# A bias table is written out 128-fold straight from the on-chip buffer by SyncE's queue, instead of in two steps over HBM

## The chip, the cores and the metric

The program runs on one core of a Trainium2 chip. A core has a matrix engine (PE, TensorE), a vector engine (DVE, VectorE), an activation engine (ACT, ScalarE), a general engine (POOL, GpSimd) and a sync engine (SP, SyncE) that here issues nearly all DMAs. Each engine runs its own list of instructions in order and waits on semaphores that others raise. DMAs are issued by an engine and carried out by 16 DMA engines. The metric is the device time of one execution in microseconds (us), the median of three runs.

## The reference

The program computes two transformer layers in float32 on 512 tokens of width 1024. Layer 0 has two kinds of attention side by side (a latent attention, "MLA", with rotary position, and a block-wise one, "MoBA", with a learned bias by distance); layer 1 has stick-breaking attention; both have a gated feed-forward part. What matters here is the bias, which is used by the MoBA half of layer 0 alone:

```python
bias_t = rel_bias.T                                  # [8 heads, 32 buckets]
rel_own = qpos[:, None] - (own * MOBA_BLOCK + offs)[None, :]
bias_own = jnp.transpose(rel_bias[t5_bucket(rel_own)], (2, 0, 1)).astype(jnp.float32)
l_own = jnp.einsum('bhqd,bhnd->bhqn', q_c, k_own).astype(jnp.float32) * scale + bias_own
```

and, for the latent half, whose weights the steps below speak of:

```python
q = jnp.einsum('bsr,rhd->bhsd', rmsnorm(c_q, q_norm_g), w_uq.reshape(...))
kv = jnp.einsum('bsr,rhd->bhsd', rmsnorm(c_kv, kv_norm_g), w_ukv.reshape(...))
```

## The kernel before, in words

Every weight comes in *chunks* of up to 512 KB. SP loads chunk c into one of three raw buffers (`load`, L328, and for the `w_ukv` chunks L1551) and may do so once the buffer's last chunk has been split. ACT rounds the raw chunk to its high part (`split_hi`, L358), DVE subtracts to get the low part (`split_lo`, L365), and PE uses both in three matmuls (L370 to L372). So the order of a chunk is: SP's DMA lands, ACT, DVE, PE. Chunks 0 to 5 are the first columns of `ab_w_in` (the six input tiles of the latent half); chunk 6 is the first `w_uq` chunk (288 KB), chunk 7 the first `w_ukv` chunk (four DMAs of 64 KB), chunk 8 the next `w_uq`, and so on.

The bias by distance is made early. PE multiplies the 33 x 8 bias table with a one-hot matrix (L1916, L1917) into two banks; DVE copies the product (L1779, L1780) to `brow`, which is `logits[0:8, 0, 0:640]`: 8 partitions (one for each head) of 640 floats (2560 bytes) each, in a buffer that the attention's first scores will overwrite. Then:

- SP waits for the copy (`brow_sb`) and writes the 20 KB to `bias_rows` in HBM (L1536, semaphore `brow_out`). Behind this DMA in SP's list stand the rotary tables `cos_sin` (L1541) and the weight loads of chunk 6 and all later chunks.
- ACT waits for `brow_out` and issues a copy inside HBM, `bias_by_distance` from `bias_rows` (L1690, semaphore `skew_out`). It reads each of the 8 rows 128 times: 1024 rows of 2560 bytes, 2.62 MB.
- POOL waits for `skew_out` and loads each head's bias skewed, 128 x 512 floats, from `bias_by_distance` (L1616), when the MoBA heads come up.
- DVE waits for `brow_out` before it writes the first scores over `brow` (`scores_dve(0)`, L1143, the instruction is L1152).

Order of the work is written out by hand in the blocks of each engine. Around the change, ACT's list is: the roundings of the latent tiles 0 to 3, `split_hi` of chunk 6, the statistics, latent tile 4, `split_hi` of chunk 7, (before: the HBM copy of the bias), the next statistics. DVE's is: tiles 0 to 3, `split_lo` of chunk 6, tile 4 with the reciprocal and diagonal of the `c_q` statistics, `split_lo` of chunk 7, tile 5, then the first MLA items. PE projects the six input tiles, spreads the statistics (L403), and then does the MLA items, the first of which needs chunk 6.

Of the kernel before, what the change touches and what calls it, by code (L numbers as in the profile page):

```python
# [26 lines left out]
F32 = mybir.dt.float32  # L27
# [5 lines left out]
P = 128  # L33
# [98 lines left out]
def bass_hybrid_two_layers(nc, x, mix_pre_g, mix_post_g, ffn_pre_g, ffn_post_g, ab_w_in,  # L132
# [2 lines left out]
    onehot_d = nc.inline_tensor(bucket_onehot(), name="bucket_onehot").ap()  # L135
    rope_d = nc.inline_tensor(rope_tables(), name="rope_tables").ap()
    bias_t = nc.dram_tensor("bias_by_distance", [8, P, 640], F32, kind="Internal")
    bias_row = nc.dram_tensor("bias_rows", [8, 640], F32, kind="Internal")

    groups = layer0_items()  # L140
    items = [it for g in groups for it in g]
# [23 lines left out]
    with ctx:  # L165
        def sem(name):
            return ctx.enter_context(nc.semaphore(name))
# [91 lines left out]
        brow = logits[0:8, 0, 0:640]  # L259
# [30 lines left out]
        in_scaled = sem("latent_scaled")  # L290
        lat_hi, lat_ready = sem("latent_hi"), sem("latent_ready")
        brow_mm, brow_sb, brow_out = sem("bias_rows_mm"), sem("bias_rows_sbuf"), sem("bias_rows_dram")
        skew_out = sem("bias_copies_dram")
        bias_in = [sem(f"bias_in{n}") for n in range(2)]
        pj_mm, pj_read, pj_hi, pj_lo = sem("proj_product"), sem("proj_bank_read"), sem("proj_hi"), sem("proj_lo")
        rp_sw, rp_cos, rp_sin, rp_done = sem("rope_swapped"), sem("rope_cos"), sem("rope_sin"), sem("rope_done")
# [31 lines left out]
        def load(sp, c, src, kt, cols, stride=None):  # L328

            if c.c0 >= NSLOT:  # L330
                sp.wait_ge(w_lo, c.n - NSLOT + 1)
            stride = stride or cols
            dst = raw[:, c.slot, 0:kt * stride].rearrange("p (k n) -> p k n", k=kt)[:, :, 0:cols]
            sp.dma_start(dst, src.rearrange("(k p) n -> p k n", p=P)).then_inc(raw_in[c.slot], 16)
# [1187 lines left out]
        @block.sync  # L1522
        def _(sp):
            def load_in(n):
                at, cols = IN_TILES[n]
                load(sp, Chunk(CH_IN + n), ab_w_in[0][:, at:at + cols], KD, cols, P)
            load_in(0)
            for t in range(TT):
                sp.dma_start(xt[:, t, :], x[0, t * P:(t + 1) * P, :]).then_inc(x_in[t], 16)
            load_in(1)  # L1530
            sp.dma_start(hot[:, :], onehot_d).then_inc(bias_in_sbuf, 16)
            sp.dma_start(rb[0:NBUCKET, :], rel_bias).then_inc(bias_in_sbuf, 16)
            for n in range(2, len(IN_TILES)):
                load_in(n)
            sp.wait_ge(brow_sb, 1)
            sp.dma_start(bias_row.ap(), brow).then_inc(brow_out, 16)  # L1536

            sp.wait_ge(brow_mm, 1)
            sp.wait_ge(h_ready, KD)
            sp.wait_ge(ssx_ready, TT)  # L1540
            sp.dma_start(cs[ROPE_ROWS, :, :], rope_d.rearrange("a r t -> r a t")).then_inc(tables_in, 16)  # L1541
            for p in range(MLA_PAIRS):
                load(sp, Chunk(CH_MLA + 2 * p), mla_w_uq[0][:, 2 * p * MLA_QH:2 * (p + 1) * MLA_QH], KQ, 2 * MLA_QH)

                c = Chunk(CH_MLA + 2 * p + 1)
                sp.wait_ge(w_lo, c.n - NSLOT + 1)
                for kv in range(2):
                    for h in range(2):
                        at = (2 * p + h) * 2 * HD + kv * HD
                        dst = raw[:, c.slot, kv * KKV * P:(kv + 1) * KKV * P].rearrange("p (k h n) -> p k h n", k=KKV, h=2)  # L1550
                        sp.dma_start(dst[:, :, h, :], mla_w_ukv[0][:, at:at + HD].rearrange("(k p) n -> p k n", p=P))\  # L1551
                            .then_inc(ukv_in[p % 2] if 2 * kv + h < 3 else raw_in[c.slot], 16)
            for m in range(MOBA_PAIRS):
                for j in range(3):
                    load(sp, Chunk(CH_MOBA + 3 * m + j),
                         ab_w_in[0][:, O3 + 512 * j + P * m:O3 + 512 * j + P * (m + 1)], KD, P)
            out_sp(sp, CH_OUT0, ab_w_out[0])
            gu_sp(sp, CH_GU0, ffn_w_gate_up[0])
            dn_sp(sp, CH_DN0, ffn_w_down[0])
            with sp.Fori(0, SB_PAIRS) as p:  # L1560
                for j in range(3):
                    load(sp, sb_chunk(p, j), sb_w_qkv[0][:, bass.ds(p * P + D * j, P)], KD, P)
            out_sp(sp, CH_OUT1, sb_w_out[0])
            gu_sp(sp, CH_GU1, ffn_w_gate_up[1])
            last_sp(sp, ffn_w_down[1])
            for t in range(TT):
                sp.wait_ge(y_even, t + 1)
                sp.wait_ge(y_odd, t + 1)
                sp.dma_start(out[0, t * P:(t + 1) * P, :], two_banks(y_tok, t)).then_inc(y_out, 16)
            sp.wait_ge(y_out, 16 * TT)  # L1570
            sp.wait_ge(brow_out, 16)

        @block.gpsimd
        def _(pool):

            nc.gpsimd.memset(ones[:, :], 1.0).then_inc(tri_ready, 1)
            pool.wait_ge(tri_ready, 1)
            nc.gpsimd.memset(eps_t[:, :], EPS).then_inc(tri_ready, 1)
            pool.wait_ge(tri_ready, 2)
            nc.gpsimd.memset(rb[NBUCKET:NBUCKET + 1, :], NEG).then_inc(tri_ready, 1)  # L1580
            pool.wait_ge(tri_ready, 3)
            nc.gpsimd.affine_select(out=ident[:, :], in_=ones[:, :], compare_op=ALU.is_equal, fill=0.0, base=0,
                                    pattern=[[-1, P]], channel_multiplier=1).then_inc(consts_ready, 1)
            nc.gpsimd.affine_select(out=tri_f[:, :], in_=ones[:, :], compare_op=ALU.is_ge, fill=0.0, base=0,
                                    pattern=[[-1, P]], channel_multiplier=1).then_inc(consts_ready, 1)

            pool.wait_ge(consts_ready, 2)
            for v in (vh, vl):
                nc.gpsimd.memset(v[:, :, :, HD:2 * HD].bitcast(F32), 0.0)

            pool.wait_ge(h_ready, KD)
            pool.wait_ge(ssx_ready, TT)
            pool.wait_ge(brow_mm, 1)
            nc.gpsimd.memset(cmask[:, :], 0.0).then_inc(v0_ready, 1)
            pool.wait_ge(v0_ready, 1)
            nc.gpsimd.affine_select(out=cmask[:, :], in_=cmask[:, :], compare_op=ALU.is_ge, fill=NEG, base=T - P,
                                    pattern=[[-1, T]], channel_multiplier=1).then_inc(v0_ready, 1)
            for n in (1, 2):
                add_squares(pool, n, N_CQ)
            add_squares(pool, 1, N_CKV)  # L1600
            pool.wait_ge(tables_in, 16)
            pool.wait_ge(sq_added, AD0[N_CKV + 1])
            rope_rows_pool(pool, tf[:, 1, :], 0, (in_scaled, 6))
            for it in items[0:8]:
                item_pool(pool, it)

            def load_bias(m):

                if m == 0:
                    pool.wait_ge(skew_out, 16)  # L1610
                if m >= 2:
                    pool.wait_ge(sc_read, 2 * MLA_PAIRS + m - 1)
                else:
                    pool.wait_ge(sc_done, 3 * 2 * MLA_PAIRS)
                skewed = bass.AP(tensor=bias_t, offset=640 * P * m + P - 1, ap=[[640 - 1, P], [1, T]])
                pool.dma_start(bias[:, m % 2, :], skewed)\  # L1616
                    .then_inc(bias_in[m % 2], 16)

            for hh in range(NH0):
                for it in slots_of_step(hh):  # L1620
                    item_pool(pool, it)
                if hh == 2 * MLA_PAIRS - 3:
                    load_bias(0)
                    load_bias(1)
                elif 2 * MLA_PAIRS - 3 < hh < NH0 - 4:
                    load_bias(hh - 2 * MLA_PAIRS + 4)
            pool.wait_ge(rp_done, 2 * MLA_PAIRS + 1)
            f_adds(pool, 0, N_POST_A0)
            res_pool(pool, 0)
            gu_pool(pool, 0)  # L1630
            f_adds(pool, 1, N_POST_F0)
            res_pool(pool, 1)

            for v in sv:
                ins = nc.gpsimd.memset(v[:, :, :, HD:2 * HD].bitcast(F32), 0.0)
            ins.then_inc(v1_ready, 1)

            def pair(pool, p, par, first=False, last=False):
                w_pool(pool, p, 0)
                w_pool(pool, p, 1)  # L1640
            sb_turns(pool, pair)
            f_adds(pool, 2, N_POST_A1)
            res_pool(pool, 2)
            gu_pool(pool, 1)
            last_pool(pool)

        @block.scalar
        def _(act):
# [25 lines left out]
            for n in range(len(IN_TILES)):  # L1674
# [4 lines left out]
                hi, _, m = lat_dst[n]  # L1679
# [6 lines left out]
                act.activation(hi[:, m, :], tf[:, n % 2, :], ACT.Copy,  # L1686
                               scale=gains[:, lat_gain[n]:lat_gain[n] + 1]).then_inc(lat_hi, 1)
                square(act, tf[:, n % 2, :], first, k)
            act.wait_ge(brow_out, 16)
            act.dma_start(bias_t.ap(), bias_row.ap().unsqueeze(1).to_broadcast([8, P, 640])).then_inc(skew_out, 16)  # L1690
            stat_act(act, N_CKV, 6, KVL)
            act.wait_ge(rp_done, 1)
            for b in range(3):
# [324 lines left out]
```

## Time and profile before

| | |
|---|---|
| median of 3 runs | 1437.26 us (1435.15 to 1437.42) |
| the profiled execution's own time | 1435.15 us |
| its span, first to last instruction | 1433.1 us |
| PE busy | 1364.2 us, 95% of the span |
| DVE, ACT, POOL busy | 51%, 37%, 17% |
| mean granted TensorE clock | 0.969 |
| DMA | 112.08 MB, 78 GB/s on average |

Times in all rows are microseconds from the span's start, unless marked ns. "DMA share" is the mean busy share of the 16 DMA engines; a share of 0.50 can be eight engines busy all the time. "PEclk" is the granted TensorE clock, 1.00 being 2.4 GHz and 0.50 being 1.2 GHz. SPq, ACTq and POOLq rows are the issuing of a DMA by that engine, not the transfer.

### The profile page before, as it was taken

To read this page: it belongs to the slowest core of one execution; us is meant where nothing else is said; L and a number is where in the kernel's file an instruction comes from. 1 tells how busy PE (TensorE), PEld (TensorE's weight loads), DVE (VectorE), ACT (ScalarE), POOL (GpSimd) and SP (SyncE) were. 2 spreads that over 40 slices of the span, in tenths; PEclk is the share of its full clock that TensorE was granted. 3 is DMA by queue.
4 is the path that set the end of the run, shared out by engine and by line. 5 is a ranking of instruction groups with operands and counts; after the bars stand their busy time and mean duration, and the time that the engine had idled before them with its cause. 6 is when DMAs were issued, how large, how long until landed. Compare 5 with 4: busy or idle time off the path is not lost.

```text
span 1433.1 us, 16882 instructions
## 1 busy us (share of the span) xinstructions
PE 1364.2 (95%) x6255; PEld 1105.4 (77%) x6255; DVE 728.1 (51%) x925; ACT 528.0 (37%) x796; POOL 238.9 (17%) x156
## 2 busy tenths in 40 slices
PE   7888999989999999999889999999979999999997
PEld 5666888866888888888667888888758888888886
DVE  4777555437545544322466565665375454453223
ACT  4466665544332232222343443332443223223112
POOL 0334000023111111000211112222221111110001
PEclk9989999998999999999897999999989999999999
DMA  5311332131333333333121111111313333332231
GB/s 153 111 47 36 81 81 70 34 103 45 112 94 102 88 102 89 92 99 94 53 59 30 58 46 44 44 44 44 92 43 102 101 89 102 90 115 88 89 103 59
DMA packets 187213, 112.08 MB, mean 78 GB/s; under 512 B 8944, under 2 KB 181557, under 8 KB 187166
## 3 DMA queue, kind: packets, MB, share of 16 engines
q1 hardware_dynamic: 185356, 106.68, 25.6%
q0 software_dynamic: 640, 2.10, 0.5%
q10 hardware_dynamic: 1170, 2.66, 0.5%
q8 instruction: 32, 0.52, 0.2%
q14 instruction: 15, 0.12, 0.0%
HBM read 109.30 MB, written 4.74 MB: 80 GB/s over the span
## 4 chain that ended last, share of the span: by engine, by line
PE 86%; DVE 6%; ACT 3%; POOL 2%; issue 2%; DMA 0%; POOLq 0%; DVEq 0%; ACTq 0%; SPq 0%
PE banks L370 27%; PE banks L372 26%; PE banks L371 26%; PE banks L1380 3%; POOL residual L606 1%; DVE w_lo L365 1%; PE banks L1190 1%; PE banks L1330 1%; DVE tf L571 1%; PE banks L403 1%; ACT u_hi L594 1%; ACT probsT_hi L1198 0%; DVE logits L1152 0%; PE banks L1903 0%; PE banks L391 0%
## 5 line engine op out<-in xcount | busy, mean ns | idle before, releaser
L365 DVE TENSOR_TENSOR w_lo<-w_raw,w_hi 128x1024 fp32r<-128x1024 f32 (+2 forms) x200 | 298.1, 1493 | 298.3 <-ACT w_hi L358 298.0
L370 PE MATMUL banks<-u_hi,w_hi 128*128 128x512 f32 x1040 | 417.3, 401 | 26.2 <-DVE u_lo L560 22.5
L372 PE MATMUL banks<-u_hi,w_lo 128*128 128x512 f32 x1040 | 410.5, 395 | 0.0
L371 PE MATMUL banks<-u_lo,w_hi 128*128 128x512 f32 x1040 | 410.5, 395 | 0.0
L358 ACT ACTIVATE w_hi<-w_raw 128x1024 fp32r<-128x1024 f32 (+2 forms) x200 | 206.1, 1031 | 248.6 <-PE banks L372 248.6
L370 PEld LDWEIGHTS banks<-u_hi,w_hi 128*128 128x128 f32 x1040 | 198.6, 191 | 78.0 <-DVE u_lo L560 18.5
L372 PEld LDWEIGHTS banks<-u_hi,w_lo 128*128 128x128 f32 x1040 | 198.3, 191 | 42.8
L371 PEld LDWEIGHTS banks<-u_lo,w_hi 128*128 128x128 f32 x1040 | 198.9, 191 | 40.9 <-issue 1.0
L693 POOL TENSOR_TENSOR up<-up,gate 128x512 f32<-128x512 f32 x44 | 72.6, 1649 | 400.8 <-DVE up L717 364.1
L677 ACT ACTIVATE gate<-gate 128x512 f32<-128x512 f32 x44 | 27.8, 632 | 215.0 <-DVE gate L713 215.0
L1400 POOL TENSOR_TENSOR stick_lo<-stick,stick_hi 128x1280 fp32r<-128x1280 f32 x16 | 56.6, 3537 | 223.5 <-DVE stick_hi L1396 223.5
L370 PE MATMUL banks<-w_hi,hidden_hi 128*128 128x512 f32 x176 | 70.3, 399 | 0.4 <-ACT h_tokens L861 0.3
L370 PE MATMUL banks<-hidden_hi,w_hi 128*128 128x512 f32 x176 | 69.8, 396 | 0.0
L371 PE MATMUL banks<-hidden_lo,w_hi 128*128 128x512 f32 x176 | 69.8, 396 | 0.0
L372 PE MATMUL banks<-hidden_hi,w_lo 128*128 128x512 f32 x176 | 69.8, 396 | 0.0
L372 PE MATMUL banks<-w_hi,hidden_lo 128*128 128x512 f32 x176 | 69.4, 395 | 0.0
L371 PE MATMUL banks<-w_lo,hidden_hi 128*128 128x512 f32 x176 | 69.0, 392 | 0.0
L717 DVE TENSOR_TENSOR up<-banks,r_pre 128x512 f32<-128x512 f32 x44 | 30.4, 690 | 71.3 <-PE banks L372 71.3
L713 DVE TENSOR_TENSOR gate<-banks,r_pre 128x512 f32<-128x512 f32 x44 | 30.4, 690 | 71.1 <-PE banks L372 71.1
L510 POOL TENSOR_TENSOR sq_sum<-sq_sum,sq_tile 128x512 f32<-128x512 f32 x18 | 23.3, 1297 | 191.9 <-ACT block_out L500 191.9
L1163 ACT ACTIVATE logits<-logits,neg_max 128x512 f32<-128x512 f32 (+1 forms) x64 | 35.2, 551 | 38.6 <-DVE neg_max L1156 38.6
L1340 ACT ACTIVATE softplus<-banks 128x1280 f32<-128x1280 f32 x16 | 19.8, 1240 | 70.9 <-PE banks L1330 70.9
(235 smaller groups left out, 1980.8 us busy)
## 6 DMA issues: line engine op xcount, KB each, us to landing
w_raw<-in_ffn_w_gate_up_dram SPq DMA_DIRECT2D x88, 512.0 KB, 3.7
w_raw<-in_ffn_w_down_dram SPq DMA_DIRECT2D x30, 512.0 KB, 3.6
w_raw<-in_sb_w_qkv_dram SPq DMA_DIRECT2D x24, 512.0 KB, 3.8
w_raw<-in_ab_w_in_dram SPq DMA_DIRECT2D x17, 512.0 KB, 3.9
w_raw<-in_ffn_w_down_dram SPq DMA_DIRECT2D x16, 448.0 KB, 3.6
w_raw<-in_ab_w_out_dram SPq DMA_DIRECT2D x8, 512.0 KB, 3.8
w_raw<-in_sb_w_out_dram SPq DMA_DIRECT2D x8, 512.0 KB, 4.5
bias_by_distance<-bias_rows ACTq DMA_DIRECT2D x1, 2560.0 KB
```

What stands on the lines that cost most here:

```text
L358: act.activation(wh[:, c.slot, 0:w], raw[:, c.slot, 0:w], ACT.Copy).then_inc(w_hi, 1)
L365: dve.tensor_tensor(wl[:, c.slot, 0:w], raw[:, c.slot, 0:w], wh[:, c.slot, 0:w].bitcast(F32), ALU.subtract).then_inc(w_lo, 1)
L370: nc.tensor.matmul(o, lh, rh, start=start, stop=False, skip_group_check=True)
L371: nc.tensor.matmul(o, lh, rl, start=False, stop=False, skip_group_check=True)
L372: return nc.tensor.matmul(o, ll, rh, start=False, stop=stop, skip_group_check=True)
L677: act.activation(gs[:, n0 % 3, :], gs[:, n0 % 3, :], ACT.Silu).then_inc(silu_done, 1)
L693: nc.gpsimd.tensor_tensor(us[:, n0 % 3, :], us[:, n0 % 3, :], gs[:, n0 % 3, :], ALU.mult)\
L713: nc.vector.tensor_tensor(gs[:, b, :], bank(2 * b), r_pre[:, :], ALU.mult).then_inc(gu_read, 1)
L717: nc.vector.tensor_tensor(us[:, b, :], bank(2 * b + 1), r_pre[:, :], ALU.mult).then_inc(gu_read, 1)
L1163: ins = act.activation(logits[:, b, at:at + w], logits[:, b, at:at + w], ACT.Exp, bias=nmx[:, b, i:i + 1], accum_out=den[:, b, i:i + 1])
L1380: mm = nc.tensor.matmul(Z[:, at:at + w], lt[:, :], n[:, COL_AT[jj]:COL_AT[jj] + w], start=False, stop=False, skip_group_check=True)
L1400: nc.gpsimd.tensor_tensor(swl[:, e, :], wf[:, :], swh[:, e, :].bitcast(F32), ALU.subtract)\
```

## The change

`bias_rows`, ACT's copy inside HBM and `skew_out` go. SP's DMA, at its old place in SP's list, now writes `bias_by_distance` itself: its source is `brow` with a repeated dimension, so that each of the 8 partitions is read 128 times. It raises `brow_out`, on which DVE's first scores still wait. POOL no longer waits ahead of the first bias load by itself; that load's other wait (the scores of all MLA heads) lies behind the wait of DVE on `brow_out`.

```diff
     bias_t = nc.dram_tensor("bias_by_distance", [8, P, 640], F32, kind="Internal")
-    bias_row = nc.dram_tensor("bias_rows", [8, 640], F32, kind="Internal")
...
-        skew_out = sem("bias_copies_dram")
...
             sp.wait_ge(brow_sb, 1)
-            sp.dma_start(bias_row.ap(), brow).then_inc(brow_out, 16)
+            sp.dma_start(bias_t.ap(), brow.unsqueeze(1).to_broadcast([8, P, 640])).then_inc(brow_out, 16)
...
-                if m == 0:
-                    pool.wait_ge(skew_out, 16)
                 if m >= 2:
                     pool.wait_ge(sc_read, 2 * MLA_PAIRS + m - 1)
...
-            act.wait_ge(brow_out, 16)
-            act.dma_start(bias_t.ap(), bias_row.ap().unsqueeze(1).to_broadcast([8, P, 640])).then_inc(skew_out, 16)
             stat_act(act, N_CKV, 6, KVL)
```

SP's list around the DMA, before. `bias_rows_sbuf` is `brow_sb`; `cos_sin` are the rotary tables; the first `in_mla_w_uq_dram` row is chunk 6, the four `in_mla_w_ukv_dram` DMAs behind it are chunk 7:

```order
L334 DMA w_raw<-in_ab_w_in_dram 128x8x96 [waits w_lo_done]
L1536 DMA bias_rows<-logits 8x640 [waits bias_rows_sbuf]
L1541 DMA cos_sin<-rope_tables 32x2x512 [waits x_square_sums,h_copied,bias_rows_mm]
L334 DMA w_raw<-in_mla_w_uq_dram 128x3x192 [waits w_lo_done]
L1551 DMA w_raw<-in_mla_w_ukv_dram 128x2x64 [waits w_lo_done]
L1551 DMA w_raw<-in_mla_w_ukv_dram 128x2x64 x3
```

And SP's list at the same place after the change:

```order
L332 DMA w_raw<-in_ab_w_in_dram 128x8x96 [waits w_lo_done]
L1534 DMA bias_by_distance<-logits 1024x1x640 [waits bias_rows_sbuf]
L1539 DMA cos_sin<-rope_tables 32x2x512 [waits x_square_sums,h_copied,bias_rows_mm]
L332 DMA w_raw<-in_mla_w_uq_dram 128x3x192 [waits w_lo_done]
L1549 DMA w_raw<-in_mla_w_ukv_dram 128x2x64 [waits w_lo_done]
L1549 DMA w_raw<-in_mla_w_ukv_dram 128x2x64 x3
```

Nothing moves in SP's list; the one DMA at this place has grown from 8 rows of 640 floats to 1024, and the same DMAs stand behind it.

ACT's list around its copy, before. `raw_in0` is the landing of chunk 6, `raw_in1,ukv_in0` that of chunk 7, `bias_rows_dram` is `brow_out`:

```order
L358 ACTIVATE w_hi<-w_raw 128x576 [waits w_used,raw_in0]
L411 ACTIVATE rms<-banks,eps 128x4 [waits stat_sums]
L1686 ACTIVATE ckv_hi<-tf,gains 128x512 [waits latent_scaled]
L439 ACTIVATE sq_tile<-tf 128x512 [waits squares_added]
L358 ACTIVATE w_hi<-w_raw 128x512 [waits w_used,raw_in1,ukv_in0]
L1690 DMA bias_by_distance<-bias_rows 1024x1x640 [waits bias_rows_dram]
L411 ACTIVATE rms<-banks,eps 128x4 [waits stat_sums]
```

And after:

```order
L356 ACTIVATE w_hi<-w_raw 128x576 [waits w_used,raw_in0]
L409 ACTIVATE rms<-banks,eps 128x4 [waits stat_sums]
L1682 ACTIVATE ckv_hi<-tf,gains 128x512 [waits latent_scaled]
L437 ACTIVATE sq_tile<-tf 128x512 [waits squares_added]
L356 ACTIVATE w_hi<-w_raw 128x512 [waits w_used,raw_in1,ukv_in0]
L409 ACTIVATE rms<-banks,eps 128x4 [waits stat_sums]
```

Only the DMA has gone from ACT's list. On DVE and PE no instruction moves; POOL's first bias load loses one of its two waits.

## Rows read from the trace of the kernel before

**Rows 1.** The page: the chain that ended last, shares of the span.

```profile
PE 86%; DVE 6%; ACT 3%; POOL 2%; issue 2%; DMA 0%; POOLq 0%; DVEq 0%; ACTq 0%; SPq 0%
```

**Rows 2.** The DMA view, 30 to 90 us: line, issuer, count, KB each.

```profile
bias_by_distance<-bias_rows ACTq DMA_DIRECT2D x1, 2560.0 KB
bias_rows<-logits SPq DMA_DIRECT2D x1, 20.0 KB
```

**Rows 3.** The timeline: SP's issues 30 to 60 us and ACT's issue (start, duration).

```profile
32.96 0.30 SPq L1536 DMA_DIRECT2D bias_rows<-logits  x1
33.70 0.34 SPq L1541 DMA_DIRECT2D cos_sin<-rope_tables  x1
34.09 0.42 SPq L334 DMA_DIRECT2D w_raw<-in_mla_w_uq_dram  x1
38.30 1.93 SPq L1551 DMA_DIRECT2D w_raw<-in_mla_w_ukv_dram  x4
...
53.05 0.76 ACTq L1690 DMA_DIRECT2D bias_by_distance<-bias_rows  x1
```

**Rows 4.** Stretches, the 20 KB write; last columns PEclk, DMA share, GB/s.

```profile
33.70:33.74 0.04, 0.04 (x2) 0.04 (x1) 0.04 (x1) 0.04 (x2) 0.03 (x1) 1.00 1.29 192
...
33.98:34.02 0.04, 0.04 (x2) 0.04 (x1) 0.04 (x1) 0.04 (x2) 0.04 (x1) 1.00 0.18 64
```

```profile
33.70:34.02 0.32, 0.32 (x3) 0.28 (x2) 0.32 (x1) 0.32 (x3) 0.30 (x1) 1.00 0.36 64
```

**Rows 5.** Stretches: the copy inside HBM, and full-width loads (4 to 8 us).

```profile
4.00:8.00 4.00, 1.64 (x8) 1.53 (x9) 1.22 (x1) 2.23 (x2) 0.00 (x0) 1.00 1.06 411
...
66.00:69.00 3.00, 2.82 (x13) 1.68 (x11) 2.97 (x3) 0.40 (x1) 2.42 (x2) 1.00 0.51 205
69.00:71.00 2.00, 0.00 (x0) 0.00 (x0) 1.97 (x5) 1.32 (x3) 0.00 (x0) 1.00 0.15 58
```

**Rows 6.** SP's line that loads x four times: issue durations and starts, landing.

```profile
L1529 SPq DMA_DIRECT2D x_tokens<-in_x_dram x4: 424/505/571, 1.3 to 3.0; - x4
DMA to landing us min/median/max: 4.9/6.1/7.2
```

**Rows 7.** Stretches with `cos_sin` and chunk 6, and chunk 7; landing of chunk 6.

```profile
34.60:36.80 2.20, 2.20 (x11) 1.85 (x10) 0.72 (x4) 2.19 (x3) 0.40 (x1) 1.00 0.72 194
...
39.20:41.80 2.60, 2.60 (x13) 2.14 (x12) 1.77 (x4) 1.25 (x2) 0.00 (x0) 1.00 0.44 101
```

```profile
DMA to landing us min/median/max: 3.0/3.0/3.0
```

**Rows 8.** The timeline of ACT and DVE: chunks 6 and 7, the first scores.

```profile
50.84 0.67 ACT L358 ACTIVATE w_hi<-w_raw 128x576 fp32r<-128x576 f32 x1
...
54.08 0.62 ACT L358 ACTIVATE w_hi<-w_raw 128x512 fp32r<-128x512 f32 x1
```

```profile
51.54 0.76 DVE L365 TENSOR_TENSOR w_lo<-w_raw,w_hi 128x576 fp32r<-128x576 f32 x1 [2.43 <-ACT w_hi L358]
...
53.02 0.87 DVE L421 TENSOR_SCALAR diag<-ident,rinv 128x128 f32<-128x128 f32 x4
...
74.35 0.67 DVE L1152 CUSTOM_DVE_ANT_0 logits<-banks,causal 128x512 f32<-128x512 f32 x1
```

**Rows 9.** The chain in order of time, 45 to 95 us: where PE hands over to DVE.

```profile
55.88 0.86 PE banks L403 x2
...
58.60 0.25 PE banks L372
...
59.39 0.69 DVE tf L1077
```

**Rows 10.** Stretches: TensorE's clock when it starts, and around 80 us.

```profile
17.00:22.00 5.00, 4.91 (x12) 3.89 (x13) 5.00 (x9) 2.90 (x4) 0.00 (x0) 0.50 0.39 105
...
75.00:83.00 8.00, 5.33 (x19) 4.34 (x18) 5.43 (x19) 6.35 (x17) 1.26 (x1) 0.50 0.13 37
```

**Rows 11.** POOL's loads from `bias_by_distance`: first and last start.

```profile
L1616 POOL DMA_DIRECT2D bias<-bias_by_distance x8: 536/537/709, 151.9 to 237.7; - x8
```

## The prediction, made before the changed kernel ran

> **What bounds the kernel now.** I read the page's chain first: TensorE carries 86% of it, and DMAs nothing [rows 1]. So a change in DMAs can only cost or give where it makes some engine wait that does not wait now. Next comes the DMA view, which shows the two transfers concerned: 20 KB issued by SP, 2560 KB issued by ACT [rows 2]. Then the timeline places their issues, at 32.96 and 53.05, and shows what stands behind the first in SP's list: the rotary tables at 33.70, chunk 6 at 34.09, chunk 7 from 38.30 [rows 3]. The reader should look for the distance between each load and its user: chunk 6 is issued at 34.09, lands 3.0 us later (37.1) [rows 7] and is split by ACT at 50.84 [rows 8], so it has 13.7 us to spare. Last I read the chain between 45 and 95 us: PE is on it until the product at 55.88 and the item behind it, then DVE at 59.39 takes over [rows 9]. Every engine follows within a microsecond or two of another here, so what delays chunk 6 past its margin delays the whole.
>
> **What goes.** ACT's copy inside HBM goes. It costs ACT 0.76 us of issuing at 53.05, and ACT splits chunk 7 at 54.08 and then waits for PE's sums; the issue hides in that wait, so I take 0 (at best 0.76 us, 0.05%). The transfer itself ran from about 55 to 70 us at a DMA share of 0.51 and 205 GB/s [rows 5]: half of the 16 engines, each at 205/8 = 25.6 GB/s, the same as in full-width loads (411/16 = 25.7). Nobody waited for it: POOL's first use is at 151.9 [rows 11], 80 us later. POOL's wait on it is therefore worth 0 as well, whether it stands or goes; if the new transfer lands by 85 us, its cover is still 65 us.
>
> **What comes: a 2.62 MB read of 8 partitions.** The source is 8 partitions of 2560 bytes, each read 128 times. What rate that has, the trace of before doesn't show at this size. It shows it at 1/128 of it, for the old DMA had the same source read once. Its 8 packets start between 33.70-33.74 (three of them: 192 GB/s x 0.04 us = 7.7 KB) and 33.98-34.02 (one), and the last took 0.18 x 0.04 x 16 = 0.12 us, so 20,480 bytes went in about 0.38 us, 54 GB/s [rows 4]. Bounds from the rows:
> - low: the rate of the copy inside HBM, 2.62 MB / 205 GB/s = 12.8 us [rows 5];
> - in between: the mean packet of the small write. The first slice alone has 1.29 x 0.04 x 16 = 0.83 engine-us for three packets, 275 ns each, against 2560 B / 25.6 GB/s = 100 ns for one of the copy. Over all eight it is 0.36 x 0.32 x 16 / 8 = 0.23 us a packet [rows 4], and 128 packets on each of 8 engines take 30 us;
> - high: 128 times the small write, 128 x 0.38 = 49 us (51 with 0.40).
>
> I take 49 us, since the row has the very source and shows eight engines together slower than two alone would be at full rate; a start-up cost in the 0.38 us would speak for a smaller value.
>
> The Trainium skill has a rule that would explain this (SBUF — State Buffer, section "Door 1: The DMA port swizzle"): the rate depends on how many of 16 ports the partitions reach, at 27.2 GB/s each, and partitions 0 to 7 reach two. An estimate by that page is 2.62 MB / 54.4 GB/s = 48 us. The small write agrees, at 54 GB/s; the copy inside HBM, with no such source, doesn't bear on it.
>
> **What stands behind it.** Does a long DMA hold up what SP issues after it? SP's four loads of x answer: issued from 1.3 to 3.0, the first lands 4.9 us after its issue (6.2) and the last 7.2 after (10.2), so 1.33 us apart, and 512 KB at 411 GB/s is 1.28 us [rows 5, 6]. They are served one after another, not side by side. The new DMA fills eight of the engines; `cos_sin` and the weights need all 16, so their half on those eight waits to the end. In SP's list nothing moves; what is queued behind are `cos_sin`, chunk 6, chunk 7 and chunk 8.
>
> **The sum.** 32.96 (issue) + 0.74 (issue to first packet of the small write) + 0.46 (the issue of 1024 rows took 0.76 in place of 0.30) = 34.2 first packet [rows 3, 4]. + 49 = 83.2. `cos_sin` and chunk 6 then move, 2.2 us, and chunk 6 lands 0.3 us behind its last data (37.1 against 36.8) [rows 7]: 85.7. ACT wants it at 50.84 [rows 8]: 34.9 us late. DVE's low part and tile 4, which stand behind it in DVE's list (51.54), and ACT's statistics, all move by this, and the whole program with them. Chunk 7 (four DMAs, 2.6 us more [rows 7]) lands at about 88.3 and is wanted at 54.08 + 34.9 = 89.0: just in time. The first scores' wait on the transfer itself, 74.35 + 34.9 = 109.3 against 84: hidden. The new stall is thus paid once, by chunk 6.
>
> A second term is TensorE's clock. It finishes its six input tiles at 55.9 and would stand until DVE's diagonal, done at 53.9 + 34.9 = 88.8. At the start of the program, after such standing, PE ran at 0.50 (1.2 GHz) from 17 to 22; later it holds 1.00; and in 75 to 83 it is again 0.50, after PE had stood between 69 and 71 [rows 5, 10]. In before it was busy with tile 5 until 55.88, 2.0 us later than the diagonal was ready, so that a part is regained. Then the spread (0.86 us) and the nine matmuls of the first item (56.74 to 58.85, 2.1 us [rows 9]) take twice as long: 2.0 lost to before's wait, 3.0 more at half clock, 1.0 net. The next sums and spread, about 2 us, may also fall in the slow stretch: between 0 and 2 more. I take 1.5 for the two (0 to 3).
>
> Sum: 34.9 + 1.5 = 36.4 us on the profiled execution's 1435.15 (its span of 1433.1 and 2.05 around it) = 1471.6. The median shown is 2.1 above that execution; I predict 1472.
>
> **Rivals.**
> 1. *The source isn't slower than HBM.* Then 34.2 + 12.8 + 2.5 = 49.5, before 50.84: chunk 6 is on time with 1.3 us in hand, and the time is 1435 to 1437, not slower. The deciding point is a transfer of 14.1 us. For it: all engines at 25.6 GB/s in both other kinds of transfer [rows 5]. Against it: the small write's packets at more than twice the 100 ns. That the first packets of any transfer may be slow keeps it alive. 15%.
> 2. *A rate in between* (packets of 0.23 us, 30 us): 34.2 + 30 + 2.5 = 66.7, 15.9 late, with 1 for the clock 1452. 6%.
> 3. *The loads pass it.* If later DMAs of SP's are served beside the long one, chunk 6 is on time and only DVE's wait at 74.35 counts: landing at about 84 gives 9.5 to 10 us, 1445 to 1447. Against it stand the landings of x [rows 6]. The Trainium skill (DMA: Bandwidth & Descriptors, "Issuing engines are not separate DMA queues") says that DMAs interleave on the 16 engines whoever issues them; for two DMAs of one issuer the rows of x show turns. 7%.
> 4. *Longer than 128 times the small write*, if reads of the same partition hinder each other once they are continuous: 60 us give 1483. 6%.
>
> That the change does not do what it says: the row form 1024x1x640 might be spread over 16 engines rather than 8. With the source as the limit it takes the same 49 us and holds up all 16, so it changes nothing in the forecast.
>
> **How the numbers follow.** Forecast 66% (1466 to 1478: 45 to 51 us of transfer, 0 to 3 for the clock, the median's 2 us). Below it lie rival 1 with 15% (1435 to 1437), rival 3 with 7% (1446), rival 2 with 6% (1452); above it rival 4 with 6%. Leaving out rival 1 and half of rival 4 leaves 18% outside: range 1444 to 1482. What can be told from no change is about 0.2%, 3 us. Faster than that needs a gain that no row offers: 2%. Rival 1 is the rest of "same": 13%. All others are slower: 85%.
>
> **What would show it.** In the trace of after: the DMA share between 35 and 83 us at 0.50 or a little more, but at 50 to 55 GB/s; chunk 6's time to landing about 50 us, not 3.0; ACT's split of 128x576 at 85 to 87 with an idle time of about 35 us before it, released by a DMA; PE's clock at 0.50 from there for some microseconds; from the second MLA item on the same distances as before. The forecast is wrong if the transfer ends before 48 us, if chunk 6 lands while it still runs, or if DVE's first scores are what waits for it.

## The result, and the profile after

The changed kernel takes 1473.57 us (median of 4 runs, 1472.71 to 1475.04) against 1437.34 us before (4 runs, 1435.15 to 1438.57). The ratio is 1.026, with a 95% interval of 1.0245 to 1.0274: 2.6% slower, 36.2 us. The span of the profiled execution went from 1433.1 to 1472.5 us.

The chain of the page, shares of the span of 1472.5 us, has two items that the page of before [rows 1] lacked: DMAs with 3% and SP's own queue with 1%.

```profile
PE 82%; DVE 6%; DMA 3%; ACT 3%; POOL 2%; issue 2%; SPq 1%; POOLq 0%; ACTq 0%; DVEq 0%
```

SP's issues in the timeline of after (start, duration), to be held against [rows 3]:

```profile
32.50 0.81 SPq L1534 DMA_DIRECT2D bias_by_distance<-logits  x1
33.44 19.88 SPq L1539 DMA_DIRECT2D cos_sin<-rope_tables  x1
53.37 4.63 SPq L332 DMA_DIRECT2D w_raw<-in_mla_w_uq_dram  x1
58.04 26.33 SPq L1549 DMA_DIRECT2D w_raw<-in_mla_w_ukv_dram  x4
```

The issue of the rotary tables, 0.34 us before, takes 19.88 us; chunk 6 is only issued at 53.37 instead of 34.09. Behind a slow transfer not only the data of the next DMAs wait, but their issue too.

The same stretch by busy time (columns as in rows 4: after PE, PEld, DVE, ACT and POOL come PEclk, DMA share, GB/s):

```profile
33.00:36.00 3.00, 3.00 (x15) 2.49 (x14) 0.98 (x3) 2.97 (x9) 1.14 (x2) 1.00 0.33 38
36.00:39.00 3.00, 3.00 (x13) 2.14 (x12) 2.66 (x7) 1.57 (x2) 0.00 (x0) 1.00 0.46 49
...
66.00:69.00 3.00, 0.00 (x0) 0.00 (x0) 0.00 (x0) 0.00 (x0) 0.00 (x0) 0.50 0.45 49
...
87.00:90.00 3.00, 0.00 (x0) 0.00 (x0) 0.71 (x2) 0.84 (x2) 0.00 (x0) 0.50 0.67 197
```

Here is the whole case in four lines. A share of 0.46 is 7.4 of 16 DMA engines busy, nearly as many as the copy inside HBM kept busy (0.51, [rows 5]), but they move 49 GB/s together instead of 205: 6.6 GB/s each, or 2560 B / 6.6 = 0.39 us a row instead of 0.10. It begins at 34.0 and its last row ends at 86.9, 53 us, and only then does the rate jump, to 197 on average from 87 to 90, when the held-back halves of `cos_sin`, chunk 6 and chunk 7 go through. In the third line every compute engine stands.

ACT and DVE in the timeline of after, to be held against [rows 8]; the brackets give the idle time before, and what ended it:

```profile
88.58 0.68 ACT L356 ACTIVATE w_hi<-w_raw 128x576 fp32r<-128x576 f32 x1 [38.10 <-DMA w_raw<-in_mla_w_uq_dram]
...
91.83 0.61 ACT L356 ACTIVATE w_hi<-w_raw 128x512 fp32r<-128x512 f32 x1
```

```profile
89.29 0.76 DVE L363 TENSOR_TENSOR w_lo<-w_raw,w_hi 128x576 fp32r<-128x576 f32 x1 [40.64 <-ACT w_hi L356]
...
112.27 0.67 DVE L1150 CUSTOM_DVE_ANT_0 logits<-banks,causal 128x512 f32<-128x512 f32 x1
```

Chunk 6 is split at 88.58 instead of 50.84. Chunk 7 follows 3.25 us behind it, as before (3.24), and the first scores stand at 112.27 instead of 74.35: the shift of 37.7 at chunk 6 is 37.9 there. One stall, paid once. DVE's wait on the transfer itself, over at about 88, never comes into play.

### The profile page after: what moved, and what is told of

Its sections match the earlier page's. It is cut to its first block, busy times and chain, and to the rows that moved or that the text cites. A ratio compares the mean times of both kernels' runs of the same rounds, so it can differ in the third digit from the quotient of the medians.

```text
span 1472.5 us, 16880 instructions
## 1 busy us (share of the span) xinstructions
PE 1369.7 (93%) x6255; PEld 1109.0 (75%) x6255; DVE 726.3 (49%) x925; ACT 528.5 (36%) x796; POOL 238.9 (16%) x156
## 3 DMA queue, kind: packets, MB, share of 16 engines
q1 hardware_dynamic: 186372, 109.28, 26.5%
## 4 chain that ended last, share of the span: by engine, by line
PE 82%; DVE 6%; DMA 3%; ACT 3%; POOL 2%; issue 2%; SPq 1%; POOLq 0%; ACTq 0%; DVEq 0%
PE banks L368 26%; PE banks L369 25%; PE banks L370 25%; PE banks L1378 3%; DMA w_raw<-in_mla_w_uq_dram 2%; SPq L1539 1%; DVE w_lo L363 1%; POOL residual L604 1%; PE banks L1188 1%; PE banks L401 1%; PE banks L1328 1%; DVE tf L569 1%; ACT u_hi L592 1%; ACT probsT_hi L1196 0%; DVE logits L1150 0%
## 5 line engine op out<-in xcount | busy, mean ns | idle before, releaser
L401 PE MATMUL banks<-diag,ones 128*128 128x512 f32 x18 | 12.4, 778 | 41.8 <-DVE diag L419 41.8
L1161 ACT ACTIVATE logits<-logits,neg_max 128x512 f32<-128x512 f32 (+1 forms) x64 | 35.2, 551 | 38.5 <-DVE neg_max L1154 38.5
```

Of the source, the lines that this page charges most:

```text
L1161: ins = act.activation(logits[:, b, at:at + w], logits[:, b, at:at + w], ACT.Exp, bias=nmx[:, b, i:i + 1], accum_out=den[:, b, i:i + 1])
```

## The experiments

Each was timed against the kernel before on the same chip. "Port" below is a word for what several neighbouring partitions seem to share when DMA engines read them.

**1. Rows on every fourth partition.** The matmul's weights get unused columns between the heads, so that the product and its copy cover 32 partitions and the transfer reads partitions 0, 4, ..., 28. Its queue, its eight engines and its 1024 rows stay.

```diff
-                rb = sb(s, "rel_bias_rows", [NBUCKET + 1, 8])
+                rb = sb(s, "rel_bias_rows", [NBUCKET + 1, 32])
-        brow = logits[0:8, 0, 0:640]
+        brow = logits[0:32:4, 0, 0:640]
+            sp.wait_ge(tri_ready, 3)
-            sp.dma_start(rb[0:NBUCKET, :], rel_bias).then_inc(bias_in_sbuf, 16)
+            sp.dma_start(rb[0:NBUCKET, 0:32:4], rel_bias, ...).then_inc(bias_in_sbuf, 16)
-            nc.gpsimd.memset(rb[NBUCKET:NBUCKET + 1, :], NEG).then_inc(tri_ready, 1)
+            nc.gpsimd.memset(rb[:, :], NEG).then_inc(tri_ready, 1)
...
```

> The changed kernel, but the eight bias rows lie on partitions 0, 4, ..., 28 instead of 0 to 7; the transfer is still 1024 rows of 2560 bytes, on eight DMA engines, from the on-chip buffer, on SP's queue. Theory A (packets took 378 ns, 4 x 94.5, because four DMA engines read through one shared port of the buffer, partitions 0-3 and 4-7 being one port each): packets fall to about 100 ns, the transfer takes 13 to 15 us (34.3 to about 49), chunk 6 lands before ACT wants it, 1436 to 1439 us. Rival B (reading the on-chip buffer repeatedly, or a zero-step source, is slow by itself, wherever the rows lie): packets stay at 378 ns and the time at 1473.

Measured: 1436.95 us (10 runs) against 1436.63 (19 runs), ratio 1.0006 (0.9993 to 1.0018). The whole loss is gone. The stretch that in after has 49 GB/s, and ACT's split of chunk 6 (no bracket: it did not wait):

```profile
36.00:39.00 3.00, 3.00 (x14) 2.28 (x13) 1.85 (x4) 1.81 (x3) 0.00 (x0) 1.00 0.68 247
```

```profile
48.78 0.67 ACT L356 ACTIVATE w_hi<-w_raw 128x576 fp32r<-128x576 f32 x1
```

The transfer took 14.0 us (32.3 to 46.3). Theory A holds, rival B falls: neither the on-chip source nor the repeated reading is slow by itself.

**2. Rows on every second partition.** As 1, with 16 columns and partitions 0, 2, ..., 14.

> As before but the eight rows lie on partitions 0, 2, ..., 14. Theory A (ports of four neighbouring partitions): two DMA engines share a port, packets of about 189 ns, the transfer takes 24 to 27 us and ends at 59 to 61, chunk 6 is ready at 61 to 62 against 50.5, so 1447 to 1450 us. Rival B: 1473. Rival C (no fixed ports; neighbours one apart disturb each other, any gap helps fully): 1437.

Measured: 1448.13 us (4 runs), ratio 1.0079 (1.0063 to 1.0096), 11.5 us slower. ACT's row for chunk 6:

```profile
62.27 0.68 ACT L356 ACTIVATE w_hi<-w_raw 128x576 fp32r<-128x576 f32 x1 [12.02 <-DMA w_raw<-in_mla_w_uq_dram]
```

and the transfer's stretch:

```profile
36.00:58.00 22.00, 19.19 (x87) 14.65 (x85) 8.91 (x14) 6.43 (x10) 2.67 (x2) 1.00 0.52 113
```

8.3 engines at 113 GB/s, 13.6 GB/s each or 0.19 us a row. Neighbour distances of 1, 2 and 4 thus give 0.39, 0.19 and about 0.10 us a row. That is what readers in groups of four partitions would show, four, two and one of them in a group; with one, a DMA engine's own rate [rows 5] is the limit. Rival C (any gap is enough) falls. But groups of eight partitions that together give 49 GB/s, the rate measured in after, fit as well: two of them would give 98 GB/s at distance 2, so 26.8 us for the 2.62 MB, and four would give 196, nearly the engines' own rate. So these three distances don't tell four from eight; eight rows on partitions 0 to 3 and 8 to 11 would, and weren't tried.

**3. Half the size.** From the kernel before:

```diff
-            sp.dma_start(bias_row.ap(), brow).then_inc(brow_out, 16)
+            sp.dma_start(bias_t.ap()[:, 0:64, :], brow.unsqueeze(1).to_broadcast([8, 64, 640])).then_inc(brow_out, 16)
...
-            act.dma_start(bias_t.ap(), bias_row.ap().unsqueeze(1).to_broadcast([8, P, 640])).then_inc(skew_out, 16)
+            act.dma_start(bias_t.ap()[:, 64:128, :], bias_t.ap()[:, 0:64, :]).then_inc(skew_out, 16)
```

> Partitions 0 to 7 again, but SP's transfer makes only 64 of the 128 copies (1.31 MB); the other 64 are made by ACT's copy inside HBM, at the place of the kernel before. Theory (SP's loads wait for the transfer's end, so the stall is its length minus a fixed margin): half of 52.9 us is 26.5, end at 34.2 + 26.5 = 60.7, chunk 6 ready at 62.0 against 50.5, 11.5 us of stall, 1447 to 1450 us. If the stall had a fixed part (a queue that is full, whatever the size), it would be more than 15 us: above 1453.

Measured: 1446.84 us (4 runs), ratio 1.0075 (1.0058 to 1.0092), 10.2 us slower; ACT waits 11.05 us for chunk 6. Half the length of 53 us, 26.5, takes that much from a stall of 38.1, leaving 11.6. At both sizes the stall is the transfer's length less a margin of about 15 us (53 - 38.1 = 14.9, 26.5 - 11.05 = 15.5); a fixed part of the stall, as a full queue would give, isn't there.

**4. The same queue place, another source.** The kernel before, where SP waits for its 20 KB write and then itself issues the copy inside HBM:

```diff
             sp.dma_start(bias_row.ap(), brow).then_inc(brow_out, 16)
+            sp.wait_ge(brow_out, 16)
+            sp.dma_start(bias_t.ap(), bias_row.ap().unsqueeze(1).to_broadcast([8, P, 640])).then_inc(skew_out, 16)
...
-            act.wait_ge(brow_out, 16)
-            act.dma_start(bias_t.ap(), bias_row.ap().unsqueeze(1).to_broadcast([8, P, 640])).then_inc(skew_out, 16)
```

> The kernel before, but SP itself waits for the 20 KB write and then issues the copy inside HBM, ahead of the rotary tables and chunk 6. Same eight DMA engines, same 2.62 MB, same queue place as the change, but a source in HBM. Theory (what costs is the source's rate, not the queue place): the small write lands at about 35, the copy takes 13 to 15.7 us from about 36.5, ends at 50 to 52, chunk 6 is ready at 51 to 54 against 50.8: 0 to 3 us slower, 1437 to 1440. Rival (2.6 MB ahead of the weights costs about 36 us whatever its source, for instance by a full queue): 1470 or more.

Measured: 1437.80 us (10 runs), ratio 1.0013 (1.0002 to 1.0025), a difference of 1.2 us that the interval just sets apart from zero, and within what was expected. The first stretch behind its start:

```profile
36.00:39.00 3.00, 3.00 (x13) 2.14 (x12) 2.66 (x6) 1.32 (x2) 0.00 (x0) 1.00 0.52 203
```

2.6 MB ahead of the weights cost about 1 us at 203 GB/s. This also tells the price of moving the copy by itself: about nothing.

**5. A buffer of its own for the rows, on SP.** The rows go into partitions 0 to 7 of the buffer `cs`, of which the rotary tables use partitions 64 to 95 only, so DVE's wait before the first scores can go; POOL's first bias load waits instead.

```diff
-        brow = logits[0:8, 0, 0:640]
+        brow_own = cs[0:8, :, :].rearrange("p a n -> p (a n)")
+        brow = brow_own[:, 0:640]
-                    dve.wait_ge(brow_out, 16)
+                if m == 0:
+                    pool.wait_ge(brow_out, 16)
...
```

> The changed kernel, but the eight bias rows have a buffer of their own (unused partitions of the rotary tables' buffer), so DVE's first scores no longer wait for the transfer; POOL's first bias load waits for it instead. Theory (only SP's queue counts: chunk 6 stands behind the transfer): the same stall, 1473 to 1474 us. Rival (DVE's wait on the transfer is part of the 36 us): less than 1465.

Measured: 1473.32 us (4 runs), ratio 1.0265 (1.0247 to 1.0282), as after. DVE's wait on the transfer has no part in the loss.

**6. The transfer on ACT's queue.** Partitions 0 to 7 again, rows in the scores' buffer.

```diff
-            sp.wait_ge(brow_sb, 1)
-            sp.dma_start(bias_t.ap(), brow.unsqueeze(1).to_broadcast([8, P, 640])).then_inc(brow_out, 16)
...
             split_hi(act, Chunk(5))
+            act.wait_ge(brow_sb, 1)
+            act.dma_start(bias_t.ap(), brow.unsqueeze(1).to_broadcast([8, P, 640])).then_inc(brow_out, 16)
```

> The changed kernel, but ACT issues the same transfer (partitions 0 to 7, 128 copies) at about 39 us, right behind its split of chunk 5; SP's queue is free of it, and the rows lie in the scores' buffer as before. Theory: chunk 6 lands on time; the transfer ends at 40 + 53 = 93; DVE's first scores wait for it, 93.5 against 74.35, 19 us, 1455 to 1458. Rival 1: SP's loads on the shared eight engines are served row by row in turn with the transfer's rows of 378 ns, so chunk 7 (64 rows on each engine, 24 us) is late too, at 64 against 54; then the scores wait still ends last at 93 and the time is the same, but ACT's idle time before chunk 7 is about 8 us. Rival 2: SP's loads are held up as much as in the change: 1473 or more.

Measured: 1458.26 us (4 runs), ratio 1.0165 (1.0144 to 1.0185), 21.7 us slower. The number is near the theory's, but not for its reason: ACT waits 21.53 us for chunk 7, at 73.46 where the trace is otherwise some 2 us ahead of before, and the first scores follow at 94.00 without a wait of DVE's (no bracket):

```profile
73.46 0.63 ACT L356 ACTIVATE w_hi<-w_raw 128x512 fp32r<-128x512 f32 x1 [21.53 <-issue]
...
94.00 0.67 DVE L1150 CUSTOM_DVE_ANT_0 logits<-banks,causal 128x512 f32<-128x512 f32 x1
```

It is rival 1's mechanism, with 21.5 us instead of 8, and without the scores' wait that this rival still had ending last.

**7. ACT's queue and a buffer of its own.** 5 and 6 together, which no wait on the transfer touches before 150 us.

> Both: ACT issues the transfer at about 39 us and the rows have their own buffer. Nothing near waits for it (POOL wants it at 152 us). Theory (it is the waits behind the transfer, not the transfer itself, that cost): 1436 to 1438. Rival 1 (turns row by row on the shared engines): chunk 7 or 8 late by some 8 to 10 us, 1444 to 1448. Rival 2 (SP's loads held up wholly): 1473.

Measured: 1461.52 us (4 runs), ratio 1.0176 (1.0159 to 1.0193), 25.0 us slower. My theory fell. ACT's waits in this trace (total, times, longest), and SP's issues:

```profile
ACT w_hi L357 <- issue: 21.9, 1, 21.9
```

```profile
38.55 10.47 SPq L1547 DMA_DIRECT2D w_raw<-in_mla_w_ukv_dram  x4
49.07 4.59 SPq L333 DMA_DIRECT2D w_raw<-in_mla_w_uq_dram  x1
```

(the wait is put down to "issue", but what ACT stands before is the split of chunk 7, whose own landing the next rows show). The line of chunk 7's four DMAs between 38 and 45 us:

```profile
L1547 SPq DMA_DIRECT2D w_raw<-in_mla_w_ukv_dram x4: 367/2666/4644, 38.6 to 44.4; - x4
...
DMA to landing us min/median/max: 2.7/22.8/31.8
```

The same line of before:

```profile
L1551 SPq DMA_DIRECT2D w_raw<-in_mla_w_ukv_dram x4: 390/469/471, 38.3 to 39.8; - x4
...
DMA to landing us min/median/max: 2.0/2.0/2.1
```

The last of the four, issued at 44.4, lands 31.8 us later, at 76.2, and ACT starts at 76.29. (The other landings of this line are less sure: three of the four DMAs count on one semaphore, so early parts of one can stand for late parts of another.) Chunk 7 is 4 x 256 rows of 256 bytes, 64 on each of 16 engines. The first was issued at 38.55; less the 2 us that such a DMA took from issue to landing before, 35.7 us are left until 76.2, 0.56 us for each of its rows on the eight engines that it shares with the transfer.

The DMA view counts how the two queues share these engines. From 56 to 59 us q10, ACT's queue, and q1, SP's, moved the same number of packets (columns: packets, MB, share of 16 engines; a packet is one row here):

```profile
q10 hardware_dynamic: 60, 0.15, 48.7%
q1 hardware_dynamic: 60, 0.02, 2.2%
```

They take turns, one row to one, and a 256-byte row pays for its turn with a 2560-byte row of 0.39 us. At that rate 64 rows would take some 26 us. The rest of the 35.7 is time in which SP's queue moved nothing there: from 42 to 44 the same view has 38 packets, all of q10. Why it stood then is open. SP's loads are thus served beside the transfer, as rival 3 of the prediction would have it for one queue, but not for free. The Trainium skill (DMA: Bandwidth & Descriptors, section "Queues, rings and completion order") says that each DMA engine goes round its queues packet by packet, and takes a packet as some 9 to 17 descriptors typically; the trace agrees with the turns, but a turn is a single row here.

**8. As 7, rows on every fourth partition.**

> As e7 (ACT issues the transfer at about 39 us, the rows in a buffer of their own), but the rows lie on partitions 0, 4, ..., 28. Theory after e7 (chunk 7's small rows take turns with the transfer's rows on the shared eight DMA engines, so their delay is the number of rows times the transfer's row time, here 102 ns instead of 378): 64 rows cost some 7 to 10 us from 40.5, chunk 7 lands at 48 to 51 against 54, 1436 to 1438. Rival (a second queue delays SP's loads for another reason, such as the issue of descriptors from two engines, which the source doesn't change): 1450 or more.

Measured: 1436.28 us (10 runs), ratio 1.0006 (0.999 to 1.0022). Chunk 7's split comes without a wait. A second queue isn't what delays it; the time that each row of the transfer takes is.

**9. As 7, issued late.** ACT issues at its old place, right before the statistics of `c_kv`.

> As e7, but ACT issues the transfer (partitions 0 to 7) where it issued its copy in the kernel before, at about 53 us, so that it runs from 55 to 108. Chunks 7 and 8 have landed by then. Theory (turns row by row): chunk 9 (four DMAs from 52.3, 64 rows on each engine, 36 us as chunk 7 took in e7) lands at about 90 against 77.4, and chunk 10 may add as much again: 13 to 25 us, 1450 to 1462. Rival (only chunk 7's place is tender; later chunks have slack enough): 1437.

Measured: 1445.53 us (4 runs), ratio 1.0067 (1.005 to 1.0084), 9.5 us slower, less than the 13 to 25 expected. Chunk 9, issued from 50.01 in this trace, went for the most part ahead of the transfer, whose first row moved at 52.4; its slowest DMA landed 21.0 us after its issue and was still in time. Chunk 10, issued at 53.97, is what ACT waits for, 3.99 us, and chunk 11 costs 3.46 more:

```profile
82.34 0.68 ACT L357 ACTIVATE w_hi<-w_raw 128x576 fp32r<-128x576 f32 x1 [3.99 <-DMA w_raw<-in_mla_w_uq_dram]
...
106.05 0.63 ACT L357 ACTIVATE w_hi<-w_raw 128x512 fp32r<-128x512 f32 x1 [3.46 <-issue]
```

Turns explain that loads of 28 us appear (53.97 to 82.3) where 3 us were usual. How much of it reaches the end depends on each chunk's slack, and there I had counted chunk 9's wrongly.

None of the versions is faster than the kernel before, which hides its copy wholly: 1 and 8 equal it within the noise and need one HBM buffer and one transfer less. What stays open: why the median of 7 is 3.3 us above that of 6 though ACT waits the same for chunk 7 (21.9 and 21.5). Of the 5.0 us between the two profiled executions (spans of 1459.5 and 1454.5), 2.5 stand before the transfer runs, at the issue of the rotary tables (33.95 and 31.46), so that a part at least has nothing to do with the change of buffer. Open too is why the transfer in after kept 7.4 engines busy and not 8: 53 us for 128 rows on each engine is 0.41 us from row to row, of which 0.39 are spent moving it. Whether partitions 32 apart share a port was not tried.

## Why the prediction was right or wrong, step by step

- *Chunk 6 behind the transfer decides, not DVE or POOL*: as forecast. ACT's wait ends on chunk 6, 1 and 4 show that it is the narrow source at this place in SP's list that costs, 5 that DVE's wait adds nothing, 3 that the stall is a length less a margin.
- *The source's rate*: the mechanism was right, the term of 49 us too small. The transfer took 53 us (34.0 to 86.9), outside the 45 to 51 us on which the forecast proper rested. The small write's 54 GB/s [rows 4] was the better of my three bounds, and the mean packet (30 us) and HBM's rate (12.8 us) were wrong; but sustained it was 49 GB/s. A row of 0.23 us in the small write was no guide to the 0.39 us of the long one, perhaps because its eight rows did not all run at once. The Trainium skill's two ports at 27.2 GB/s (SBUF — State Buffer, "Door 1: The DMA port swizzle") give an estimate of 48 us, 5 us less than measured: the two together gave 49 GB/s, not 54. Experiments 1 and 2 agree with its grouping by four partitions, but, as said there, don't prove it.
- *Served one after another*: right for the data. What I left out is SP's issuing: 19.88 and 26.33 us for issues of 0.34 and 1.93. It did not add to the time, since chunk 7's last issue ended at 84.4, before the transfer did. One of the signs named in advance missed by it: chunk 6's time from issue to landing was 35.2 us, not about 50, as it was issued 19 us later. That the x loads' turns say nothing about two queues was also not thought of: 7 showed turns row by row.
- *The tail of 2.5 us* behind the transfer was 1.7 (86.9 to 88.58), as half the rows of `cos_sin` and chunk 6 had already moved on the free engines.
- *The clock term of 1.5 us* missed. TensorE restarted at half clock, as forecast, but from chunk 6 to the first scores this added 0.2 us (37.7 to 37.9), the slack at 55.88 covering the rest.
- *The sum*: 1472 against 1473.57 is closer than its terms, and that is luck. The transfer was put 4 us too short, its start 0.2 us too late, its tail 0.8 too long, the clock 1.3 too dear: 36.4 + 4.0 - 0.2 - 0.8 - 1.3 is about 38, as the first scores have it (37.9). The medians differ by less, 36.2; the spells at half clock below can account for the rest, which no run shows by itself. Also, the 36.4 was added to the profiled execution's 1435.15; on the median, 2.1 higher, it would have given 1473.7.

The rows on the clock: after's restart, at 0.50 and then 0.99:

```profile
91.00:97.00 6.00, 5.30 (x11) 3.02 (x12) 4.94 (x10) 1.45 (x3) 3.56 (x3) 0.50 0.39 94
97.00:103.00 6.00, 4.89 (x24) 3.12 (x23) 3.68 (x9) 3.21 (x5) 2.96 (x3) 0.99 0.02 4
```

And about the same work further on, of before, where TensorE fell to half clock for a while:

```profile
136.00:147.00 11.00, 9.44 (x36) 7.51 (x37) 6.71 (x18) 7.03 (x16) 3.81 (x3) 0.69 0.00 0
```

and of after, where it did not:

```profile
172.00:183.00 11.00, 8.78 (x49) 6.93 (x48) 8.03 (x20) 7.12 (x17) 3.88 (x4) 1.00 0.01 1
```

There the shift shrank: POOL's first load from `bias_by_distance` starts at 186.7 in after against 151.9 [rows 11], 34.8 us later. By the end of these two executions it is 39.4 us. Such spells come and go over the program and move single executions by a few microseconds; the medians differ by 36.2.

## What to carry to other kernels

When a transfer reads few partitions, count how many groups of neighbours they lie in before trusting a rate from full-width loads. A group is four partitions by the Trainium skill (SBUF — State Buffer, "Door 1: The DMA port swizzle"), and four or eight by these runs: eight neighbouring partitions gave 49 GB/s and 0.39 us a row, eight partitions four apart about 0.10 us a row, as in the copy inside HBM. Then ask what is queued behind it, on its own queue (the loads wait, even their issuing) and on the other (a small row waits for a long one at every turn), and how much slack the tightest of these loads has. The same transfer in two steps, a small write and a copy inside HBM, was not waste: the small write met the narrow source once instead of 128 times.

## What the runs showed of the hardware that I had not expected

- The issue of a 128 KB DMA took 19.88 us, and of four 64 KB ones 26.33 us, behind a slow transfer on the same queue.
- A slow transfer on one queue stretched a chunk of 256-byte rows on the other (four DMAs of 64 KB): its last DMA landed 32 us after its issue instead of 2, while the transfer itself took 53 us either way.
- The rate fell in steps with the distance of the partitions: about 0.1, 0.19 and 0.39 us for a row of 2560 bytes at distances of 4, 2 and 1.
